# A two-layer hybrid decoder trunk with product-key experts: a ring of 8 expert rows instead of 10, rows weighted in parts of two instead of four, and the values' projection held in SBUF for both token tiles of a layer

## What was changed

The ring of expert rows has 8 places instead of 10. The dot products, the GELU's small operations, the weights and the diagonals go in parts of two rows instead of four (256 rounds, not 128); TensorE's loop over rows is the same. The two pieces of the attention values' projection, `v_a`, go to SBUF of their own, loaded once in each layer, and stay there for the second token tile; their loads leave the ring of four.

```diff
--- before.py
+++ after.py
@@ -35,7 +35,9 @@
 N_GROUP = NSEL // GROUP
 SLOTS = PH * N_GROUP
 HEADS = TILES * PH
-UV_RING = 10
+UV_RING = 8
+PART = 2
+N_PART = NSEL // PART
 DIAGS = 2 * GROUP
 
 
@@ -43,6 +45,8 @@
 W_RING = 4
 IN_UNITS = ("q_a", "k_a", "v_a", "q_r", "k_r", "v_r0", "v_r1", "g_r0", "g_r1",
             "gate_a0", "gate_a1", "gate_r0", "gate_r1")
+
+HELD = (("v_a", 0), ("v_a", 1))
 BY_ROWS = IN_UNITS[:9] + ("mix0", "mix1")
 PIECE_ROWS = ([(u, half) for u in IN_UNITS + ("moba", "ret0", "ret1", "mix0", "mix1") for half in range(2)]
               + [("query", h) for h in range(PH)])
@@ -92,7 +96,7 @@
         fills.append(("q", head))
 
     def mix(tile, step):
-        pieces.extend((tile,) + p for p in MIX_PIECES.get(step, ()))
+        pieces.extend((tile,) + p for p in MIX_PIECES.get(step, ()) if p not in HELD)
         fills.extend((tile, f) for f in mix_fills(tile % NT, step))
 
     for step in MIX_STEPS:
@@ -151,6 +155,7 @@
 
         uv_sb = sb("uv_sb", UV_RING * 2 * D)
         w_ring = sb("w_ring", W_RING * PIECE)
+        hold_sb = sb("hold_sb", len(HELD) * PIECE)
         const_sb = sb("const_sb", N_CONST)
         x_sb = sb("x_sb", NT * D)
         kv_sb = sb("kv_sb", 2 * 4 * SEQ + NT * BLK + NT * D)
@@ -247,6 +252,7 @@
         tables_in = sem("tables_in")
         lnp_in = sem("lnp_in")
         keys_in = sem("keys_in")
+        hold_in = sem("hold_in")
         w_in = [sem(f"w_arrived{s}") for s in range(W_RING)]
         half_used = sem("half_used")
         bank_full = [sem(f"bank_full{b}") for b in range(BANKS)]
@@ -305,6 +311,12 @@
                         wait_full(sp, fill)
                 sp.dma_start(w_ring[:, n % W_RING * PIECE:(n % W_RING + 1) * PIECE],
                              w[tile // NT, PIECE_ROWS.index((unit, half))]).then_inc(w_in[n % W_RING], 16)
+                if (unit, half) == ("k_r", 1) and tile % NT == 0:
+                    if tile:
+                        wait_full(sp, (tile - 1, "v_a"))
+                    for m, name in enumerate(HELD):
+                        sp.dma_start(hold_sb[:, m * PIECE:(m + 1) * PIECE],
+                                     w[tile // NT, PIECE_ROWS.index(name)]).then_inc(hold_in, 16)
                 if n == W_RING:
                     sp.dma_start(xs[:, 1, :], x[0, P:SEQ, :]).then_inc(x_in[1], 16)
                 if (unit, half) == ("gate_r0", 0) and tile % NT == 0:
@@ -337,6 +349,10 @@
                 return bank_of(fill)
 
             def piece(tile, unit, half):
+                if (unit, half) in HELD:
+                    m = HELD.index((unit, half))
+                    pe.wait_ge(hold_in, 16 * len(HELD) * (tile // NT + 1))
+                    return hold_sb[:, m * PIECE:(m + 1) * PIECE]
                 n = PIECE_NO[(tile, unit, half)]
                 pe.wait_ge(w_in[n % W_RING], 16 * (n // W_RING + 1))
                 return w_ring[:, n % W_RING * PIECE:(n % W_RING + 1) * PIECE]
@@ -355,7 +371,10 @@
                     for k in range(4):
                         last = pe.matmul(bank, lhs[:, 4 * half + k, :], part[:, k, :],
                                          start=(half + k == 0), stop=(half == 1 and k == 3))
-                    last.then_inc(full((tile, unit)) if half else half_used, 1)
+                    if half:
+                        last.then_inc(full((tile, unit)), 1)
+                    elif (unit, half) not in HELD:
+                        last.then_inc(half_used, 1)
 
             def by_columns(tile, unit, half, fill, rhs):
 
@@ -677,14 +696,14 @@
                 act.wait_ge(top_done, head + 1)
                 act.activation(gexp, fs, ACT.Exp, bias=fneg, accum_out=gsum).then_inc(fexp_done, 1)
 
-            def tanh_of(head, g):
-                cols = slice(g * GROUP, (g + 1) * GROUP)
-                act.wait_ge(pre_done, head * N_GROUP + g + 1)
+            def tanh_of(head, r):
+                cols = slice(r * PART, (r + 1) * PART)
+                act.wait_ge(pre_done, head * N_PART + r + 1)
                 act.activation(hth[:, cols], hx[:, cols], ACT.Tanh, scale=GELU_C).then_inc(tanh_done, 1)
 
-            def diagonals(head, g):
-                act.wait_ge(wts_done, head * N_GROUP + g + 1)
-                for j in range(g * GROUP, (g + 1) * GROUP):
+            def diagonals(head, r):
+                act.wait_ge(wts_done, head * N_PART + r + 1)
+                for j in range(r * PART, (r + 1) * PART):
                     n = head * NSEL + j
                     if n >= DIAGS:
                         act.wait_ge(uv_used, n - DIAGS + 1)
@@ -711,8 +730,9 @@
                         act.wait_ge(uv_used, stage * PH * NSEL)
                         act.activation(xs[:, (stage - 1) % NT, :], acc.rearrange("p a n -> p (a n)"),
                                        ACT.Copy).then_inc(acc_out, 1)
-                    tanh_of(head, g)
-                    diagonals(head, g)
+                    for r in range(g * GROUP // PART, (g + 1) * GROUP // PART):
+                        tanh_of(head, r)
+                        diagonals(head, r)
                     if slot in MIX_STEPS:
                         next(mix, None)
                     if slot in SCORE_AT and here(stage, SCORE_AT[slot]):
@@ -968,8 +988,8 @@
                 else:
                     select_experts(head)
 
-            def dots(head, g):
-                for j in range(g * GROUP, (g + 1) * GROUP):
+            def dots(head, r):
+                for j in range(r * PART, (r + 1) * PART):
                     n = head * NSEL + j
                     s = n % UV_RING
                     dve.wait_ge(uv_in[s], 16 * (n // UV_RING + 1))
@@ -985,16 +1005,16 @@
                 dve.tensor_scalar(gq[head % 2], gexp, ginv, 0.5, ALU.mult, ALU.mult)
                 settle()
 
-            def before_tanh(head, g):
-                c = slice(g * GROUP, (g + 1) * GROUP)
+            def before_tanh(head, r):
+                c = slice(r * PART, (r + 1) * PART)
                 dve.scalar_tensor_tensor(hx[:, c], hd[:, c], GELU_A, hd[:, c], ALU.mult, ALU.mult)
                 dve.tensor_tensor(gh[:, c], gq[head % 2][:, c], hd[:, c], ALU.mult)
                 settle()
                 dve.scalar_tensor_tensor(hx[:, c], hx[:, c], 1.0, hd[:, c], ALU.add, ALU.mult).then_inc(pre_done, 1)
 
-            def weights(head, g):
-                c = slice(g * GROUP, (g + 1) * GROUP)
-                dve.wait_ge(tanh_done, head * N_GROUP + g + 1)
+            def weights(head, r):
+                c = slice(r * PART, (r + 1) * PART)
+                dve.wait_ge(tanh_done, head * N_PART + r + 1)
                 dve.scalar_tensor_tensor(wts[:, c], hth[:, c], 1.0, gh[:, c], ALU.add, ALU.mult).then_inc(wts_done, 1)
 
             def second_norm(tile, src):
@@ -1020,9 +1040,10 @@
                     if slot == 0:
                         dve.tensor_copy(x_ps, xs[:, stage % NT, :])
                         settle()
-                    dots(head, g)
-                    before_tanh(head, g)
-                    weights(head, g)
+                    for r in range(g * GROUP // PART, (g + 1) * GROUP // PART):
+                        dots(head, r)
+                        before_tanh(head, r)
+                        weights(head, r)
                     if (stage, slot) == (0, 0):
                         select(1, 2)
                     if slot == 0 and stage:
```

## What the kernel has to compute

```python
def token_mixer(x, w_in, w_moba_out, w_ret_out, w_out):
    proj = jnp.einsum('bsd,de->bse', x, w_in)
    q_a, k_a, v_a, q_r, k_r, v_r, g_r, gate_a, gate_r = jnp.split(proj, SPLIT_POINTS, axis=-1)
    ...
    y_a = moba_attention(qa, ka, va)[:, :, :S]
    ...
    y_r = group_norm(retention(qr, kr, vr)[:, :, :S])
    ...
    y_r = jax.nn.silu(g_r) * y_r
    branch_a = jnp.einsum('bse,ed->bsd', y_a, w_moba_out)
    branch_r = jnp.einsum('bse,ed->bsd', y_r, w_ret_out)
    merged = jax.nn.sigmoid(gate_a) * branch_a + jax.nn.sigmoid(gate_r) * branch_r
    return jnp.einsum('bsd,de->bse', merged, w_out)

def peer_ffn(x, w_query, sub_keys, expert_u, expert_v):
    ...
    def one_chunk(xc):
        q = jnp.einsum('ld,de->le', xc, w_query).reshape(L, PEER_HEADS, 2, PEER_KEY_DIM // 2)
        s = jnp.einsum('lhpd,pkd->lhpk', q, sub_keys).astype(jnp.float32)
        s_top, i_top = lax.top_k(s, PEER_TOPK)
        ...
        fin_s, fin_pos = lax.top_k(cand_s, PEER_TOPK)
        fin_i = jnp.take_along_axis(cand_i, fin_pos, axis=-1)
        g = jax.nn.softmax(fin_s, axis=-1).astype(xc.dtype)
        u = expert_u[fin_i]
        h = jax.nn.gelu(jnp.einsum('ld,lhkd->lhk', xc, u))
        v = expert_v[fin_i]
        return jnp.einsum('lhk,lhkd->ld', g * h, v)
    ...

def reference(x, ...):
    for l in range(DEPTH):
        mix = token_mixer(x, w_in[l], w_moba_out[l], w_ret_out[l], w_out[l])
        x = layer_norm(DN_ALPHA * x + mix, ln1_g[l], ln1_b[l])
        ffn = peer_ffn(x, peer_w_query[l], peer_sub_keys[l], peer_u[l], peer_v[l])
        x = layer_norm(DN_ALPHA * x + ffn, ln2_g[l], ln2_b[l])
    return x
```

## Baseline

| | before |
|---|---|
| median of three runs | 1865.07 us (1863.81 to 1866.39) |
| profiled execution's own time | 1863.79 us |
| its span | 1862.0 us |
| TensorE (PE) busy | 1651.3 us, 89% |
| VectorE (DVE) busy | 1119.5 us, 60% |
| GpSimd (POOL) busy | 483.8 us, 26% |
| ScalarE (ACT) busy | 294.0 us, 16% |
| moved by DMA | 733.57 MB, 394 GB/s in the mean |
| of it by gathers, in 512 issues | 536.90 MB |

### Its profile

How to read it: one execution, slowest core, us unless ns; L and a number is a source line. 1 busy time by engine, 2 the same in 40 slices (tenths; PEclk the granted TensorE clock), 3 DMA queues, 4 the chain that set the end, 5 groups by cost and what they waited for, 6 DMA issues and landing times.

```text
span 1862.0 us, 19169 instructions
## 1 busy us (share of the span) xinstructions
PE 1651.3 (89%) x6196; PEld 930.7 (50%) x6196; DVE 1119.5 (60%) x3162; ACT 294.0 (16%) x946; POOL 483.8 (26%) x516
## 2 busy tenths in 40 slices
PE   7997599999987889999987879999998777889876
PEld 3595255577643445457744435557764333434332
DVE  1113666565565767556566776747456677777764
ACT  0200112211111111211111111211111111111110
POOL 0000322222223322322222322222223333334331
PEclk9998799999989999999998999999999998999898
DMA  8686999999999999999999999999999999999994
GB/s 308 236 286 214 390 421 420 421 420 420 421 421 414 403 381 421 421 421 420 420 421 420 407 382 421 421 422 405 421 420 420 421 422 363 422 421 421 421 422 206
DMA packets 102596, 733.57 MB, mean 394 GB/s; under 512 B 11360, under 2 KB 12000, under 8 KB 14304
## 3 DMA queue, kind: packets, MB, share of 16 engines
q0 software_dynamic: 73728, 536.90, 69.7%
q1 hardware_dynamic: 26464, 186.92, 25.2%
q10 hardware_dynamic: 2304, 8.53, 1.2%
HBM read 731.26 MB, written 1.05 MB: 393 GB/s over the span
## 4 chain that ended last, share of the span: by engine, by line
PE 60%; DMA 24%; DVE 8%; issue 4%; POOL 2%; ACT 1%; DVEq 1%; POOLq 0%; SPq 0%; ACTq 0%
PE banks L542 29%; DMA uv_sb<-in_peer_uv,ints 24%; PE banks L356 14%; PE banks L367 8%; PE banks L516 5%; DVE uv_sb L977 4%; POOL uv_sb L327 2%; PE banks L487 1%; PE banks L347 1%; DVEq L728 1%; ACT diag_sb L691 1%; PE banks L451 1%; PE banks L462 1%; DMA w_ring<-in_w 0%; ACT small L683 0%
## 5 line engine op out<-in xcount | busy, mean ns | idle before, releaser
L542 PE MATMUL banks<-uv_sb,diag_sb 128*128 128x512 f32 x2048 | 954.8, 621 | 172.8 <-ACT diag_sb L691 172.5
L327 POOL DMA_INDIRECT uv_sb<-in_peer_uv,ints x512 | 483.6, 944 | 1345.6 <-PE banks L542 1135.4
L977 DVE CUSTOM_DVE_ANT_0 uv_sb<-uv_sb,banks 128x1024 f32<-128x1024 f32 x512 | 610.8, 1219 | 342.3 <-DMA uv_sb<-in_peer_uv,ints 332.3
L542 PEld LDWEIGHTS banks<-uv_sb,diag_sb 128*128 128x128 f32 x2048 | 398.3, 199 | 675.8 <-issue 466.3
L356 PE MATMUL banks<-w_ring,xT_sb 128*128 128x512 f32 x576 | 255.6, 598 | 5.6 <-ACT xT_sb L571 5.6
L683 ACT ACTIVATE small<-small 128x4 f32<-128x4 f32 x128 | 26.4, 206 | 1079.3 <-DVE small L993 1079.3
L356 PEld LDWEIGHTS banks<-w_ring,xT_sb 128*128 128x128 f32 x576 | 108.3, 192 | 133.8 <-issue 127.6
L691 ACT ACTIVATE diag_sb<-const_sb,small 128x128 f32<-128x128 f32 x512 | 163.6, 390 | 29.7 <-DVE small L998 29.7
L516 PEld LDWEIGHTS banks<-x1T_sb,w_ring 128*128 128x128 f32 x1024 | 121.5, 196 | 13.5 <-issue 12.4
L516 PE MATMUL banks<-x1T_sb,w_ring 128*128 128x128 f32 x1024 | 122.1, 279 | 0.7 <-ACT x1T_sb L571 0.7
L367 PEld LDWEIGHTS banks<-xT_sb,w_ring 128*128 128x128 f32 x1024 | 116.5, 192 | 3.1 <-issue 2.9
(11 more groups left out here) (111 smaller groups left out, 827.4 us busy)
## 6 DMA issues: line engine op xcount, KB each, us to landing
w_ring<-in_w SPq DMA_DIRECT2D x176, 1024.0 KB, 9.4
uv_sb<-in_peer_uv,ints POOLq DMA_INDIRECT x512, 13.7
pg_sb<-in_ln_g ACTq DMA_DIRECT2D x7, 512.0 KB, 8.6
pg_sb<-in_ln_b ACTq DMA_DIRECT2D x7, 512.0 KB, 12.0
const_sb<-in_consts ACTq DMA_DIRECT2D x1, 1096.0 KB, 7.6
x_sb<-in_x SPq DMA_DIRECT2D x2, 512.0 KB, 4.8
out<-x_sb SPq DMA_DIRECT2D x2, 512.0 KB, 7.9
keys_sb<-in_peer_sub_keys SPq DMA_DIRECT2D x2, 128.0 KB, 9.5
```

Of the source, the lines that this page charges most:

```text
L327: pool.indirect_dma_start(uv_rows[:, n % UV_RING, :], None, uv_flat, bass.IndirectOffsetOnAxis(ap=idx[h % 3][:, j:j + 1], axis=0)).then_in ...
L542: last = pe.matmul(acc[:, hf, :], diags[:, n % DIAGS, :], uv_rows[:, n % UV_RING, D + hf * BLK:D + (hf + 1) * BLK], start=False, stop=(hea ...
L977: dve.tensor_tensor_reduce(out=row, in0=row, in1=x_ps, scale=1.0, scalar=0.0, op0=ALU.mult, op1=ALU.add, accum_out=hd[:, j:j + 1])
```

## Timing with the edit

The edit cost 0.65% of the run time.

| | before | after |
|---|---|---|
| median | 1865.73 us (1863.81 to 1868.1, 4 runs) | 1877.97 us (1876.88 to 1879.11, 4 runs) |
| ratio to before | | 1.0065, 95% interval 1.0048 to 1.0082 |
| span of the profiled execution | 1862.0 us | 1875.1 us |
| VectorE busy | 1119.5 us | 1189.4 us |
| moved by DMA | 733.57 MB at 394 GB/s | 729.44 MB at 389 GB/s |

A forecast was written before the change was run, and what follows sets the result against it. The prediction took the kernel as bound for most of the span by bytes its DMA engines move, TensorE close behind. Terms -6 - 3.4 + 4, about -5 us, led to 1859 us, range 1848 to 1872 us.

The forecast's parts named there:

- the term for the shorter ring: At three stage ends, with two rows fewer outstanding: 1 to 2 us added at each, +4 us.
- the earlier release: In the ring, a pair released 3 to 5 us sooner than a group pays for most of 5 us less cushion.
- The bytes: In each layer's second token tile, four loads fewer: half to two thirds of 10.0 us comes back, -6 us.
- The end: Behind the last row's dot product, two of four rows are already done: TensorE's 7.15 us falls by 3.4 us.
- 128 further rounds: Small operations on VectorE, about 1.0 us each, 128 us in all, stay hidden with little to spare.
- The strongest way to the other side: Stage ends starve DMA 5 us each, VectorE delays last-stage rows, bytes return nothing: 1873 us; slower of any kind 0.25.

## Afterwards

### Why the prediction was wrong

The forecast was 1859 us, faster by about 6 us (its terms add up to 5.4 us). The measured time is 1877.97 us against 1865.73 us, slower by 12.2 us.

**The main cause is the shorter ring.** A place of the ring is one gathered row pair that DMA may move ahead, 1.05 MB or 2.49 us at the 421 GB/s that the profile shows in saturated stretches. With parts of two and no held pieces, the kernel took 1865.53 us with 10 places, 1869.38 us with 9 and 1880.71 us with 8: two places cost 15.2 us, more than the whole change lost. The Trainium skill, page "DMA: Bandwidth & Descriptors", section "Where 436 GB/s comes from", puts the ceiling of a core's 16 ports at 435 GB/s. The 421 GB/s of these traces are near it, so the saturated stretches have next to nothing left to give, and time lost with DMA idle stays lost.

**The failed step** is the term for the shorter ring. The prediction held that a pair's release, 3 to 5 us sooner than a group's, pays for most of the shorter ring. It put only what is lost at the second norm behind each of three stage ends into the sum, 1 to 2 us each, 4 us in all. The ring's two places cost 15.2 us against the right partner (parts of two with 10 places). Two things were wrong in it. First, the earlier release was counted as a gain that could be set against the ring. With 10 places parts of two are worth nothing (1865.53 against 1865.00 us); with 8 they are worth 45.1 us (1925.84 to 1880.71 us). They only repair what the ring of 8 breaks, and not all of it. Second, the loss was looked for at the second norm, and most of it lies elsewhere. In the slots before the three ends, ahead of the norm (540 to 640, 980 to 1080, 1500 to 1530 us), DMA moved 414, 413 and 401 GB/s with 10 places and 398, 395 and 369 GB/s with 8, parts of two in both. That is 10.4 us at 421 GB/s, where the forecast had nothing, since the earlier release was to pay for it. There GpSimd once waits 7 to 9 us for a place in each stage while VectorE selects the next stage's first experts. In the stretches with the norm it is 1.7 us, less than the 4 us forecast, and in the rest of the three stages some 3 us.

**The bytes.** The forecast took -6 us of the possible 10.0 us for four loads fewer, because in these stretches TensorE is the chain without a gap. With the four loads left out and the ring at 10 the kernel took 1858.61 us against 1864.99 us, -6.4 us: the size was right for a ring of 10. That it came out so evenly is in part luck, since the lead of that kernel was 2.8, 4.0 and 4.6 us at the starts of the three later stages: the first layer's two loads gave most of it and the second layer's two only 0.6 us by the last start. And the change pays for those bytes with ring places: two held pieces take as many columns of SBUF as two places, and what TensorE's tight stretches leave of DMA time can be kept only as rows in the ring. With 8 places and parts of two the rate from 300 to 400 us was 415 GB/s with all loads and 394 GB/s with held pieces: the missing 2.1 MB are the two saved loads, and nothing took their place. At 8 places the worth of the held pieces isn't shown: their ratio to before went from 1.0091 to 1.0065 with parts of two and from 1.0328 to 1.0342 with parts of four, with intervals that overlap.

**The end.** Forecast: 3.4 us for parts of two, because TensorE has two rows less behind the last one. Its 7.15 us became 5.41 us. The matmuls did halve, from 16 to 8, but eight took more than half the time of sixteen. TensorE had idled for 2.17 us just before the eight, and its granted clock over them was 0.69, between its two levels (1.2 and 2.4 GHz); the sixteen came behind others without a pause, at a clock of 1.00. The term was mis-sized; it measured 1.7 us.

**VectorE.** Its 128 further rounds stayed all but hidden, as forecast. It was busy 68 us longer with parts of two at 10 places (1187.2 against 1119.5 us), for a ratio of 1.0004. That is a balance: in the profiled executions the last row's dot product started 3.2 us later than before, and the shorter end gave 1.7 us back.

**The sum by measured terms**: parts of two at 10 places +0.5 us, then two places fewer +15.2 us, then the held pieces -2.7 us (hardly clear of noise) make +13.0 us; measured +12.2 us. These are steps from one kernel to the next, so they must add up; the 0.8 us between the sums are the two medians of the kernel before. The strongest way to the other side was named with 1873 us: the ring starves DMA for its full 5 us at each stage end, and VectorE's rounds delay rows in the last stage. Three times 5 us is near the 15.2 us, but most of that loss isn't at the norm; and the second half, VectorE's rounds, isn't seen in the times.

The division of the 15 us by stretch is read from one profiled execution of each kernel. That VectorE's selection of experts makes the slots before a stage end so dear is argued from the timelines; a kernel with the selection elsewhere wasn't tried. A ring of 10 together with the held pieces wasn't run either.

### What to carry to other kernels

A ring's places are worth the time over which one engine must be carried while another waits. Find every gap in releases (here 7 to 9 us before each stage end as well as 11 to 13 us behind it) and the tightest stretches of the consumer, and look at the DMA rate in each. Price a lost place at up to one transfer (here 2.49 us) for each gap, also for those that cost nothing yet. Two places cost 15.2 us here over three stages with a mixer, about the 5 us of two transfers in each. Before trading a place for fewer bytes, ask in which stretch those bytes are moved and whether the time can be kept. Where a ring has only two groups' places, the size of the release is as strong a lever as the ring: 45 us here at 8 places, and nothing at 10. A change of both has to be costed as a pair, each part against the kernel that has the other.

### What the runs showed that was not expected

The loss grows steeply as places go: 4 us for the tenth, 11 to 12 us for the ninth (parts of two), and 60.8 us for both where rows are released by fours. In that last kernel the stage without a mixer, in which TensorE is busy for only 78 of 100 us, ran at 388 GB/s instead of 421, and one undisturbed turn of the ring took 20.45 us for rows that DMA moves in 19.9 us. A loop with so little to spare catches no delay up.

A short wait of TensorE can be paid for twice. With 8 places and parts of two it waited 2.50 us at 777 us for a row. Then eight matmuls took 5.20 us instead of the 3.60 us of the eight before the wait, and the granted clock from 777 to 780 us was 0.50, the lower of its two levels (1.2 GHz). So 1.6 us came on top of the 2.50 us. The last eight matmuls of the changed kernel, behind a wait of 2.17 us, took 5.41 us in the same way.

Gathers of 1.05 MB, issued 1.72 us apart, ran at 421 GB/s as long as several were asked for. The Trainium skill, "DMA: Bandwidth & Descriptors", section "Measured (HBM→SBUF, 128 partitions, SWDGE, issued from GpSimd)", has 341 GB/s for a transfer of 1 MB and 425 GB/s for one of 16 MB. This trace shows the rate of the large one with transfers of the small size; how it would be with one at a time, no run here shows.
